# Output-projection operands split across heads on ScalarE and GpSimd, five first halves ahead, gate products moved behind two weightings

**Profile.** One profiled execution on the slowest core, in us unless ns is written; L12 is line 12 of the kernel. 1 busy time (PEld: TensorE's weight loads), 2 busy tenths in 40 slices (PEclk: granted clock), 3 DMA queues, 4 the chain that ended last, 5 costly groups with the idle time before them and its releaser, 6 DMA issues.

```text
span 849.4 us, 12947 instructions; the slowest of 8 cores (842.3 to 849.4 us)
## 1 busy us (share of the span) xinstructions
PE 786.0 (93%) x4676; PEld 683.7 (80%) x4676; DVE 475.5 (56%) x622; ACT 305.2 (36%) x473; POOL 229.1 (27%) x161
## 2 busy tenths in 40 slices
PE   4879999999799998799999999999998889999996
PEld 2538899898799898789997796896885789999882
DVE  2839424694575565326454486485577734299202
ACT  4624310322361112643365265175285043221001
POOL 0012110411244411430244526328228155200000
PEclk9989999999999999899999999999999999999999
DMA  8994337346843455843321034034130334799980
GB/s 250 326 298 125 116 108 227 96 125 174 211 125 124 150 174 161 274 134 115 100 79 71 1 101 171 27 100 149 50 101 0 101 97 134 225 322 310 331 311 25
DMA packets 35162, 129.85 MB, mean 153 GB/s; under 512 B 3842, under 2 KB 5514, under 8 KB 33948
## 3 DMA queue, kind: packets, MB, share of 16 engines
q1 hardware_dynamic: 34524, 123.78, 46.8%
q10 hardware_dynamic: 576, 5.24, 2.1%
HBM read 116.95 MB, written 12.06 MB: 152 GB/s over the span
## 4 chain that ended last, share of the span: by engine, by line
PE 46%; DVE 21%; DMA 13%; ACT 5%; DVEq 5%; issue 4%; POOL 2%; POOLq 1%; ACTq 1%; SPq 1%
PE ps L785 7%; PE ps L787 7%; PE ps L786 7%; PE ps L1084 6%; DMA ada<-in_ada_w 5%; PE ps L1091 3%; PE ps L1220 3%; PE ps L1190 3%; DVE acc L1609 2%; PE ps L881 2%; DMA w_raw<-in_tiles 2%; DMA v_scratch<-v_tok 2%; DVE k_t L1709 2%; DVE dn L1958 2%; PE ps L1203 2%
## 5 line engine op out<-in xcount | busy, mean ns | idle before, releaser
L474 POOL TENSOR_TENSOR w_lo<-w_raw,w_hi 128x1024 fp32r<-128x1024 f32 x65 | 160.3, 2474 | 431.9 <-ACT w_hi L1241 428.3
L1241 ACT ACTIVATE w_hi<-w_raw 128x1024 fp32r<-128x1024 f32 x74 | 76.5, 1056 | 68.8 <-DMA w_raw<-in_tiles 52.1
L785 PE MATMUL ps<-hw,w_hi 128*128 128x368 f32 (+1 forms) x256 | 89.4, 349 | 8.2 <-POOL w_lo L474 7.5
L785 PE MATMUL ps<-w_hi,h_hi 128*128 128x256 f32 (+1 forms) x320 | 91.6, 286 | 0.5 <-POOL w_lo L474 0.5
L787 PE MATMUL ps<-w_hi,h_lo 128*128 128x256 f32 (+1 forms) x320 | 91.1, 285 | 0.0
L786 PE MATMUL ps<-w_lo,h_hi 128*128 128x256 f32 (+1 forms) x320 | 90.9, 284 | 0.0
L786 PE MATMUL ps<-hw,w_hi 128*128 128x368 f32 (+1 forms) x256 | 86.2, 337 | 0.0
L787 PE MATMUL ps<-hw,w_lo 128*128 128x368 f32 (+1 forms) x256 | 86.1, 336 | 0.0
L1084 PE MATMUL ps<-p_buf,v_tok 128*128 128x368 f32 (+7 forms) x320 | 74.5, 377 | 10.8 <-DVEq L2006 10.7
L1084 PEld LDWEIGHTS ps<-p_buf,v_tok 128*128 128x128 f32 x320 | 53.5, 190 | 35.3 <-issue 17.2
L1609 DVE SCALAR_TENSOR_TENSOR acc<-ada,c_silu,acc 128x1024 f32<-128x1024 f32 x28 | 45.5, 1623 | 35.9 <-DMA ada<-in_ada_w 33.4
(11 more groups left out here) (261 smaller groups left out, 1582.2 us busy)
## 6 DMA issues: line engine op xcount, KB each, us to landing
w_raw<-in_tiles SPq DMA_DIRECT2D x74, 512.0 KB, 3.7
w_two<-in_tiles SPq DMA_DIRECT2D x28, 1024.0 KB, 21.1
ada<-in_ada_w SPq DMA_DIRECT2D x32, 512.0 KB, 4.6
ada_buf<-in_ada_w SPq DMA_DIRECT2D x16, 512.0 KB, 18.7
x_raw<-in_x_tok SPq DMA_DIRECT2D x8, 512.0 KB, 12.8
st_scratch<-st SPq DMA_DIRECT2D x16, 192.0 KB, 5.7
v_raw<-st_scratch SPq DMA_DIRECT2D x6, 512.0 KB, 7.0
xh_scratch<-xh_t SPq DMA_DIRECT2D x6, 512.0 KB, 3.7
```

The lines of the kernel that those rows point to most:

```text
L474: return eng.tensor_tensor(w_lo[s][:], w_raw[s][:], w_hi[s][:].bitcast(F32), ALU.subtract)
L785: pe.matmul(dst, ah, bh, start=start, stop=False)
L1241: act.activation(w_hi[SLOT[n]][:], w_raw[SLOT[n]][:], ACT.Copy).then_inc(w_high, 1)
```

**Timings so far.**

| what | value |
|---|---|
| median of 3 runs | 851.45 us (850.28 to 911.64) |
| the profiled execution | 850.98 us, span 849.4 us on the slowest core |
| TensorE busy | 786.0 us, 93% |
| VectorE / ScalarE / GpSimd busy | 475.5 / 305.2 / 229.1 us |
| weight tile, issue to landing (median) | 3.7 us |
| `w_hi` (L1241, ScalarE), mean | 1056 ns |
| `w_lo` (L474, GpSimd), mean | 2474 ns |
| `p_sum` (L772, GpSimd), mean | 654 ns |
| chain that ended last | PE 46%, DVE 21%, DMA 13% |

**Computes.**

```python
def _even_out(h, extra, head_g, fw, wout, dtype):
    o, z_a, u_b, z_b = extra
    B, H, T, Dh = h.shape
    h = jax.nn.sigmoid(o.astype(f32)).reshape(B, T, H, Dh) * h.transpose(0, 2, 1, 3)
    h = h * lax.rsqrt(jnp.mean(h * h, axis=-1, keepdims=True) + EPS)
    y_a = h.reshape(B, T, D_A) * head_g.astype(f32) * jax.nn.silu(z_a.astype(f32))
    y_b = _fourier_mix(u_b, fw) * jax.nn.silu(z_b.astype(f32))
    y = jnp.concatenate([y_a, y_b], axis=-1).astype(dtype)
    return y @ wout
...
# Even layers: an input projection, a bidirectional chunkwise mLSTM (4 heads of 256), the Fourier mixer,
# then y @ wout (2048 x 1024). Odd layer: a grid pooling mixer and its own projections. Last: an RMSNorm.
```

**Patch.** The high parts of `y_f` are made by ScalarE at the end of head 0 and the low parts by GpSimd after head 0's sums. The two blocks of `y` of each finished head are split in the next head, by the same two engines; only the last two blocks are still split by VectorE. VectorE multiplies a head's z gate into `y` after the weightings of chunks 0 and 1 of the next head, instead of before them. Five first halves of the projection are taken before the first second half, instead of four. Buffers are laid out anew so that the split parts can live through the heads, and the loads for the odd layer no longer wait for the low parts. The amount of arithmetic is the same.

```diff
-WO_STEPS = [(m, 0) for m in range(4)] + [(m, 1) for m in range(4)] + [(m, half) for m in range(4, KB) for half in range(2)]
+WO_AHEAD = 5
+WO_STEPS = [(m, half) for half in range(2) for m in range(WO_AHEAD)] + [(m, half) for m in range(WO_AHEAD, KB) for half in range(2)]
...
+        y_hi = at("y_hi", [P, KB, NW], F32R, W2)
...
-            sp.wait_ge(y_low, KB)
-            sp.wait_ge(yf_low, KB)
             for i in range(RING_LATE):
                 load_late(i)
...
+                if h == 0:
+                    for m in range(KB):
+                        pool.wait_ge(yf_high, m + 1)
+                        pool.tensor_tensor(yf_lo[:, m, :], y_f[:, m, :], yf_hi[:, m, :].bitcast(F32), ALU.subtract
+                                           ).then_inc(yf_low, 1)
+                else:
+                    for m in range(2 * h - 2, 2 * h):
+                        pool.wait_ge(y_high, m + 1)
+                        pool.tensor_tensor(y_lo[:, m, :], y[:, m, :], y_hi[:, m, :].bitcast(F32), ALU.subtract
+                                           ).then_inc(y_low, 1)
                 if h + 1 < HEADS:
                     low_to(("za", 2 * h + 3))
...
-                    if h == HEADS - 1 and j > GATE_J:
...
-                        for n in early_y(j):
-                            y_high_of(n)
+                    if h == 0 and j >= NCH - KB // 2:
+                        act.wait_ge(yf_done, GROUPS)
+                        for m in range(2 * (j - NCH + KB // 2), 2 * (j - NCH + KB // 2) + 2):
+                            act.activation(yf_hi[:, m, :], y_f[:, m, :], ACT.Copy).then_inc(yf_high, 1)
+                    if h and j in (NCH - 2, NCH - 1):
+                        act.wait_ge(y_done, h)
+                        y_high_of(2 * h - 2 + j - (NCH - 2))
...
+            def gated_head(h):
+
                     RP.read(dve, ("za", 2 * h - 2))
                     RP.read(dve, ("za", 2 * h - 1))
                     for i in range(2):
...
                 for j in range(NCH):
                     if j >= (EARLY if h else NCC):
                         diagonal(h, j)
                     if j:
                         weight(j - 1)
-                    if h == HEADS - 1:
-                        for n in early_y(j - 1):
-                            low_y += 1
-                            dve.wait_ge(y_high, low_y)
-                            low_of(n)
+                    if h and j == NCC:
+                        gated_head(h)
                 weight(NCH - 1)
                 between(h + 1)
+            gated_head(HEADS)
+            for m in Y_LAST:
+                dve.wait_ge(y_high, m + 1)
+                dve.tensor_tensor(y_lo[:, m, :], y[:, m, :], y_hi[:, m, :].bitcast(F32), ALU.subtract).then_inc(y_last, 1)
```

More of the change, by code:

```diff
@@ L282, in program @@
         fw = [r(f"fw{i}", [P, 2, DH]) for i in range(2)]
-        G_AT = r.at
+        E_AT = r.at
+        e_rows = r("e_rows", [1, GROUPS, NW])
+        g_tmp = at("g_tmp", [2 * HEADS, 2, NW], F32, E_AT)
         g_rows = r("g_rows", [64, 2, NW], F32R)
         row_of = r("row_of", [64, 2 * HEADS], F32R)
-        e_rows = r("e_rows", [1, GROUPS, NW])
-        g_tmp = at("g_tmp", [2 * HEADS, 2, NW], F32, r.at - size([1, GROUPS, NW]))
         Z_AT = HA_END - size([P, KB, NW])
@@ L297, in program @@
         u_lo = [r(f"u_lo{i}", [P, 2, NW], F32R) for i in range(2)]
-        r = Region(HA, G_AT)
+        LATE_END = HA + (RING_LATE - RING) * 2 * BLOCK
+        r = Region(HA, LATE_END)
         PB = 4
@@ L312, in program @@
         z_s = r("z_s", [P, 2, NW])
-        y = r("y", [P, KB, NW])
+        y = at("y", [P, KB, NW], F32, LATE_END)
+        y_lo = at("y_lo", [P, KB, NW], F32R, LATE_END)
+        YF_HI = LATE_END + size([P, KB, NW])
+        yf_hi = at("yf_hi", [P, KB, NW], F32R, YF_HI)
+        YF_END = YF_HI + size([P, KB, NW])
+        yf_lo = at("yf_lo", [P, KB, NW], F32R, Z_AT)
+        y_hi = at("y_hi", [P, KB, NW], F32R, W2)
         r = Region(spare, spare_end)
         dn = r("dn", [P, 2, NW])
-        r = Region(KVA, END)
-        y_hi = r("y_hi", [P, 2 * KB, NW], F32R)
-        y_lo = r("y_lo", [P, 2 * KB, NW], F32R)
         r = Region(KVB, KVA)
@@ L328, in program @@
             w_two[i] = r(f"w_two{i}", [P, 2, D])
+        box_h = r("box_h", [P, KB * GRID_H * (WIN_W - 1)])
+        r = Region(YF_HI, YF_END)
+        f_g = r("f_g", [P, D])
+        o_buf = r("o_buf", [P, D])
+        r = Region(YF_END, Z_AT)
+        x1_sq = [r(f"x1_sq{i}", [P, NW]) for i in range(2)]
+        rs1 = r("rs1", [P, NW])
+        rs_own = r("rs_own", [P, NO])
+        z_shift = r("z_shift", [P, GROUPS, 4])
+        z1 = at("z1", [P, GROUPS, 4, NO], F32, Z_AT)
+        r = Region(spare, spare_end)
+        cmask = r("cmask", [P, NW])
+        inv = r("inv", [P, GROUPS, NO])
+        r = Region(KVA, W1)
         x1 = r("x1", [P, KB, NW])
@@ L331, in program @@
         own = r("own", [P, KB, NO + 1])
[L332 to L340, removed]
+        r = Region(W1, END)
+        box_v = r("box_v", [P, KB * 19 * (WIN_W - 3)])
         xn = r("xn", [P, KB, NW])
-        box_v = r("box_v", [P, KB * 19 * (WIN_W - 3)])
         pm = [r(f"pm{i}", [P, KB, NO]) for i in range(2)]
@@ L345, in program @@
         y2 = [r(f"y2_{i}", [P, 4, NO]) for i in range(2)]
-        z1 = r("z1", [P, GROUPS, 4, NO])
-        f_g = r("f_g", [P, D])
-        o_buf = r("o_buf", [P, D])
         ps = [stack.enter_context(nc.psum_tensor(f"ps{i}", [P, 2, 512], F32)) for i in range(4)]
@@ L506, in program @@
         num_read, hh_gated, hh_sq, y_done = [sem(n) for n in ("num_read", "hh_gated", "hh_sq", "y_done")]
-        y_high, y_low, yf_low = sem("y_high"), sem("y_low"), sem("yf_low")
+        y_high, y_low, yf_high, yf_low, y_last = [sem(n) for n in ("y_high", "y_low", "yf_high", "yf_low", "y_last")]
         c_xw, c_cm, c_last, c_g1 = sem("c_xw"), sem("c_cm"), sem("c_last"), sem("c_g1")
@@ L541, in program @@
         GATE_J = 3
[L542 to L546, removed]
+        Y_LAST = range(KB - 2, KB)
         @block.sync
@@ L1119, in half_product @@
                             tail_job(job, HEADS)
+                    k = n % KB
                     if m == 0:
                         if half == 0:
-                            pe.wait_ge(yf_low, n + 1)
-                        else:
-                            pe.wait_ge(y_low, n - KB + 1)
-                    c = slice((n % KB) * P, (n % KB + 1) * P)
-                    ins = three(dst[:, 0:NW], w_hi[s][:, c], w_lo[s][:, c], y_hi[:, n, :], y_lo[:, n, :], n == 0, n == 2 * KB - 1)
+                            pe.wait_ge(yf_low, k + 1)
+                        elif k in Y_LAST:
+                            pe.wait_ge(y_last, k - Y_LAST[0] + 1)
+                        else:
+                            pe.wait_ge(y_low, k + 1)
+                    c = slice(k * P, (k + 1) * P)
+                    hi, lo = (y_hi, y_lo) if half else (yf_hi, yf_lo)
+                    ins = three(dst[:, 0:NW], w_hi[s][:, c], w_lo[s][:, c], hi[:, k, :], lo[:, k, :], n == 0, n == 2 * KB - 1)
                 ins.then_inc(RE.done if half else wo_half, 1)
@@ L1533, in gate_output, with y_high_of @@
                     used(("za", 2 * h + i))
-            def y_high_of(n):
-                src = y_f[:, n, :] if n < KB else y[:, n - KB, :]
-                act.activation(y_hi[:, n, :], src, ACT.Copy).then_inc(y_high, 1)
+            def y_high_of(m):
+                act.activation(y_hi[:, m, :], y[:, m, :], ACT.Copy).then_inc(y_high, 1)
             between(0)
@@ L1545, in _ @@
                         highs_to(TI[("za", 2 * h + 1)] + RING)
-                    if h == HEADS - 1 and j > GATE_J:
[L1547 to L1550, removed]
-                        for n in early_y(j):
-                            y_high_of(n)
+                    if h == 0 and j >= NCH - KB // 2:
[5 more added lines that the diff above has]
+                        y_high_of(2 * h - 2 + j - (NCH - 2))
                 between(h + 1)
             act.wait_ge(y_done, HEADS)
-            for n in range(2 * KB - 2, 2 * KB):
-                y_high_of(n)
+            for m in Y_LAST:
+                y_high_of(m)
             for m, half in WO_STEPS:
@@ L1994, in _ @@
             between(0)
-            low_y = 0
             for h in range(HEADS):
@@ L2006, in weight @@
                     dve.drain().then_inc(RS.out(("s", h, j)), 1)
[L2008 to L2011, removed]
                 for j in range(NCH):
```

**Forecast.** TensorE was taken to bound the kernel, so only its waits could be won: 7.0 + 3.0 + 3.3 = 13.3 us, from 851.45 to about 838 us, range 833 to 843.5 us.

**Outcome.** The edit saved 1.1% of the run time.

The changed kernel takes 842.67 us (median) against 851.42 us for the kernel before, measured side by side: ratio 0.9887, 95% interval 0.9848 to 0.9927. The forecast was 838 us, a gain of 13.3 us.

What follows compares the result with a forecast made beforehand.

Steps and rivals of the forecast that it cites:

- the three terms: Forecast gains in TensorE's waits: head 3 7.0 us, start of heads 1 to 3 3.0 us, projection 3.3 us.
- The splits in head 3: Head 3, first values product to next job: 34.1 us against head 2's 27.1; taking y splits off VectorE gives 7.0 us.
- The gate products behind two weightings: Start of heads 1 to 3: TensorE's 1.24 us wait for the first weighting goes; 3.6 us, taken as 3.0.
- run while TensorE is busy: Start of heads 1 to 3: gate products put behind two weightings overlap TensorE's work, winning 3 x 1.2 = 3.6 us.
- this lateness: In each of three heads ScalarE's z gate waits about 4 us longer for y; exponentials held back equally would cost 12 us.
- just enough slack for the exponentials: ScalarE's exponentials seem able to absorb the z gate's later start; otherwise, with GpSimd's subtractions stretching VectorE's chain, about 855 us.
- GpSimd's eight subtractions after head 0: After head 0, about 0.65 us each, they may hold up VectorE; so 3.0 us was taken, not 3.6.
- Five first halves ahead: Projection: TensorE's 3.26 us wait and some 1.5 us of slow clock could go; net 3.3 us or a bit more.
- a seventh high part ahead of the square root: Projection: ScalarE's extra high part moves the table load from 684.5 to 686.7 us; the chain ends 2.2 us later.
- 4.0 us of cover: Projection: a fifth first half is 24 matmuls, covering TensorE's wait for the last low parts and the slow clock after it.
- where 1.5 us had been counted: Projection: about 1.5 us of TensorE's wait was expected to stay, as the chain ends 2.2 us later.
- Nothing behind the projection changes: Behind the projection only the starting time changes; no gain or loss was counted there.

**Why the prediction was right or wrong.**

The change made the kernel faster by 8.8 us (851.42 to 842.67 us), and the main cause is one of its parts: the split of the projection's input was taken off VectorE in head 3. With this part alone the kernel took 842.58 us against 850.40 us. Stage by stage, head 3 gave 7.3 of the 8.9 us by which the two traces' spans differ, 7.0 by the splits and 0.3 by the gate products. The forecast of 838 us had a range up to 843.5 us, so the measured time lies inside it by 0.8 us; as two of the three terms came to a third of their size, it was the width of the range that held it.

- **The splits in head 3, forecast 7.0 us: right, in mechanism and size.** VectorE did fourteen subtractions there, in front of the diagonals and weightings for which TensorE waited. With only the place of the splits and of the buffers changed, head 3 fell from 34.13 to 27.12 us, the 27.11 us of head 2. With twelve subtractions put back on VectorE in head 3 and ScalarE's copies left where the change has them, it rose from 27.75 to 34.19 us, by 6.4 us, with the buffers in their new places.
- **The gate products behind two weightings, forecast 3.0 us: a term mis-sized, 1.0 us measured.** The step that failed was that the products would "run while TensorE is busy" and so cost nothing. The 1.2 us wait at a head's start did go: the first values product came 28.4 us after the last head's denominator job instead of 29.5 us. But the second of the two products now ran beside GpSimd's low part of a weight tile; the two took 3.23 us instead of 1.11 us, and ScalarE's z gate and the high parts behind it came 4.7 us later. I had named this lateness and judged that there was just enough slack for the exponentials. I had not followed it through the high parts to GpSimd, which then waited 1.27 us, and through GpSimd's sums to the buffer ring. That gave back 0.8 us in each head: with the products behind one weighting a head took 58.24 us, against 59.04 us in the change and 59.37 us before. That is 1.1 us a head, so behind one weighting this term would have been about its forecast size.
- **GpSimd's eight subtractions after head 0, feared to delay VectorE: they did not.** For this fear 3.0 us and not 3.6 us were counted. They took 7.49 us (0.94 us each, not 0.65 us), and the three denominator instructions that VectorE ran beside them took 0.54, 0.54 and 2.45 us, as before.
- **Five first halves ahead, forecast 3.3 us: mis-sized, 0.9 us on the slowest cores, 1.5 us in the mean of all eight, and 0.4 to 0.9 us between four and five halves with all else as in the change.** The forecast that a seventh high part ahead of the square root delays it was right: the root's table load came 18.6 us after the head's end instead of 16.0 us, 2.7 us later against a forecast 2.2 us. The step that failed was that a fifth first half is "4.0 us of cover". It can't start before that same square root has read its sum, because it takes the root's PSUM bank. So TensorE waited 2.82 us in front of it, where 1.5 us had been counted, instead of 3.26 us behind four, and on five of the eight cores the lower clock came after it as before. With one high part less ahead of the root, this wait was 0.31 us and the projection stage 67.8 to 68.3 us on all cores, against 68.5 to 70.9 us.
- **Nothing behind the projection changes: right.** It took 109.34 us before, 109.25 us after.

The sum of the terms was 13.3 us, the two traces' spans differ by 8.9 us (849.4 to 840.5 us); the 4.4 us between them are the two mis-sized terms, 2.0 and 2.4 us.

**What to carry to other kernels.**

Work taken off an engine pays in full where a trace shows the same stage running faster elsewhere without that work: head 2 was the measure of head 3. Before counting on more independent work as cover for a wait, look at what that work itself takes, and above all at whose bank or buffer it needs; here the cover waited for the very instruction it should have covered. And work put off behind a critical instruction must be followed to all its readers: the gate products were off TensorE's path, but three engines later they were on it again.

**What the runs showed of the hardware.**

- VectorE's gate product, which reads two SBUF operands (`hh`, `z_s`), takes 0.60 us alone. Started 0.1 us behind a 128x1024 `w_lo` on GpSimd it took 2.69 us and ended 0.4 us after that `w_lo`; beside GpSimd's sums (128x368) two of them took 1.10 and 1.13 us. Both times GpSimd was busy during nearly all of it; what differed was its instruction. The instructions that read one operand from PSUM (`dn<-ps,em_bc`, 0.54 us) stayed the same beside GpSimd's subtractions. The Trainium skill, "GPSIMD Engine Reference", section Specifications, says that GpSimd's SBUF interfaces are shared with VectorE, with contention for VectorE instructions that have two SBUF inputs; the trace agrees.
- After a wait of 2.2 to 3.3 us TensorE's clock fell on some cores and not on others of one execution: behind 3.26 us on all eight in the kernel before, but on four of eight with four halves ahead; behind 2.2 to 2.8 us on five of eight in the changed kernel. There the granted clock was 0.80 and 0.77 in two stretches of 4 us on core 2, and 1.00 throughout on cores 4 and 7, whose projection stages were 68.5 and 68.7 us against 70.7 us. Inside the slow stretch (683 to 685 us on core 2) the granted clock was 0.50. The slow matmuls started 0.31 us apart, the fast ones 0.17 us. So a wait of this size cost up to about 2 us more than its length (in the changed kernel the stage less its wait was 66.3 to 66.7 us on the three cores without the fall, 67.7 to 68.4 us on the five with it; with the splits alone 69.1 us on two cores), and which core pays is not fixed. The Trainium skill, "TensorE: Matmul & The Clock Gate", section What's actually happening, tells of two states, 1.2 and 2.4 GHz; the granted clocks of 0.50 and 1.00 agree, and the two spacings nearly do.
